# Order of the matmuls in the transposed projections: weight row outside, 128-column block inside

**Profile.** How to read it: one execution, slowest core, us unless ns; L and a number is a source line. 1 busy time by engine, 2 the same in 40 slices (tenths; PEclk the granted TensorE clock), 3 DMA queues, 4 the chain that set the end, 5 groups by cost and what they waited for, 6 DMA issues and landing times.

```text
span 1228.7 us, 15989 instructions
## 1 busy us (share of the span) xinstructions
PE 1217.5 (99%) x6164; PEld 1024.2 (83%) x6164; DVE 726.8 (59%) x873; ACT 558.1 (45%) x724; POOL 40.7 (3%) x47
## 2 busy tenths in 40 slices
PE   8999999999999999999999999999999999999997
PEld 7888888888888888888888888888888788887876
DVE  6654464464464464465465466665456577676776
ACT  6644334344343343343343346343445566473463
POOL 0000000000000000000000010000000000000000
PEclk9999999999999999999999999999999999999999
DMA  9955555555555555555555575655543345544522
GB/s 336 349 176 193 190 171 190 186 171 193 183 171 197 178 172 201 173 174 201 171 177 197 174 254 192 220 175 178 198 143 132 137 148 168 183 153 143 165 69 103
DMA packets 130094, 223.82 MB, mean 182 GB/s; under 512 B 7184, under 2 KB 40480, under 8 KB 129664
## 3 DMA queue, kind: packets, MB, share of 16 engines
q1 hardware_dynamic: 128032, 215.90, 52.4%
q0 software_dynamic: 1728, 7.10, 1.6%
q10 hardware_dynamic: 288, 0.18, 0.0%
HBM read 221.06 MB, written 2.10 MB: 182 GB/s over the span
## 4 chain that ended last, share of the span: by engine, by line
PE 96%; DMA 2%; issue 1%; SPq 0%; DVE 0%; ACT 0%; POOLq 0%; POOL 0%; DVEq 0%
PE acc L1114 23%; PE acc L1089 16%; PE acc L1091 16%; PE acc L1090 16%; PE acc L1115 12%; PE side L1255 2%; PE side L1338 2%; DMA w_raw<-in_ret_w_in 2%; PE side L1089 1%; PE side L1091 1%; PE side L1090 1%; PE side L1326 1%; PE side L1280 1%; PE side L1171 1%; PE side L1200 1%
## 5 line engine op out<-in xcount | busy, mean ns | idle before, releaser
L736 DVE TENSOR_TENSOR w_lo<-w_raw,w_hi 128x2048 fp32r<-128x2048 f32 x196 | 448.3, 2289 | 332.5 <-ACT w_hi L489 331.4
L489 ACT CAST w_hi<-w_raw 128x2048 fp32r<-128x2048 f32 x196 | 373.2, 1910 | 353.5 <-PE acc L1091 241.4
L1114 PE MATMUL acc<-hT,w_hi 128*128 128x512 f32 x1216 | 431.7, 399 | 0.0
L1115 PE MATMUL acc<-hT,w_lo 128*128 128x256 f32 x1216 | 340.3, 280 | 0.0
L1114 PEld LDWEIGHTS acc<-hT,w_hi 128*128 128x128 f32 x1216 | 228.2, 188 | 54.0 <-issue 0.6
L1115 PEld LDWEIGHTS acc<-hT,w_lo 128*128 128x128 f32 x1216 | 229.5, 189 | 0.7
L1089 PE MATMUL acc<-w_hi,hT 128*128 128x512 f32 x544 | 213.4, 392 | 2.4 <-DVE qT L786 2.4
L1091 PE MATMUL acc<-w_hi,hT 128*128 128x512 f32 x544 | 212.4, 390 | 0.0
L1090 PE MATMUL acc<-w_lo,hT 128*128 128x512 f32 x544 | 212.3, 390 | 0.0
L1089 PE MATMUL acc<-w_hi,yT_hi 128*128 128x512 f32 x320 | 125.6, 393 | 0.0
L1091 PE MATMUL acc<-w_hi,yT_lo 128*128 128x512 f32 x320 | 124.6, 389 | 0.0
(11 more groups left out here) (190 smaller groups left out, 882.4 us busy)
## 6 DMA issues: line engine op xcount, KB each, us to landing
w_raw<-in_ret_w_in SPq DMA_DIRECT2D x184, 512.0 KB, 4.3
w_raw<-in_nsa_w_in SPq DMA_DIRECT2D x112, 512.0 KB, 4.2
w_raw<-in_ret_w_out SPq DMA_DIRECT2D x64, 512.0 KB, 4.4
w_raw<-in_nsa_w_out SPq DMA_DIRECT2D x32, 512.0 KB, 4.7
w_raw<-in_ret_w_in SPq DMA_DIRECT2D x15, 256.0 KB, 5.6
res<-in_x SPq DMA_DIRECT2D x2, 1024.0 KB, 11.2
arena<-in_nsa_cmp_w_k POOLq DMA_DIRECT2D x1, 2048.0 KB, 11.0
arena<-in_nsa_cmp_w_v POOLq DMA_DIRECT2D x1, 2048.0 KB, 10.5
```

The lines of the kernel that those rows point to most:

```text
L489: act.copy(w_hi[:, s, :, :], w_raw[:, s, :, :]).then_inc(hi_done, 1)
L736: dve.tensor_tensor(w_lo[:, s, :, :], w_raw[:, s, :, :], w_hi[:, s, :, :].bitcast(F32), ALU.subtract).then_inc(lo_done, 1)
L1114: pe.matmul(parts[m][:, :], w_hi[:, s, i, w], hT[:, k, :, :], start=(k == 0), stop=False)
L1115: ins = pe.matmul(parts[m][:, 0:S], w_lo[:, s, i, w], hT[:, k, 0, :], start=False, stop=(k == KT - 1))
```

**Timings so far.**

- median of three runs: 1227.62 us
- profiled execution, from the first to the last instruction: 1228.7 us
- TensorE busy with matmuls: 1217.5 us, 99% of the span
- TensorE loading weights: 1024.2 us, 83%
- VectorE busy: 726.8 us, 59%
- ScalarE busy: 558.1 us, 45%
- mean granted TensorE clock: 0.998

**Task.**

```python
hn = rmsnorm(h, norm_g[i])
proj = hn @ w_in                       # layer 0: q | k | v | gate;  layer 1: q | 6 x kv | g | z
q, k, v, gate = jnp.split(proj, [RET_QK_W, 2 * RET_QK_W, 2 * RET_QK_W + RET_V_W], axis=-1)
...
y = jax.nn.silu(gate) * o
h = h + y @ w_out
```

**Patch.** In the first three chunks of a transposed group the two loops change places: the weight row `i` is outside, and the block `m` inside. A pair goes to the first bank, the next pair to the second, and so on round the four banks, four times. The matmuls are the same ones, with the same operands; each bank still sums its rows in the same order. The four waits for free banks stand at the four pairs of the first row. The fourth chunk (`s` = 3), which announces each finished block with `part_done`, keeps its order.

```diff
                 pe.wait_ge(lo_done, n + 1)
+                if s < RING - 1 and not between:
+                    for i in range(KPC):
+                        k = KPC * s + i
+                        for m in range(4):
+                            if k == 0:
+                                pe.wait_ge(*bank_free(m // 2, m % 2, uses[m // 2]))
+                            w = slice(m * P, (m + 1) * P)
+                            pe.matmul(parts[m][:, :], w_hi[:, s, i, w], hT[:, k, :, :], start=(k == 0), stop=False)
+                            ins = pe.matmul(parts[m][:, 0:S], w_lo[:, s, i, w], hT[:, k, 0, :], start=False, stop=False)
+                    ins.then_inc(chunk_done, 1)
+                    return
                 for m in range(4):
```

**Effect.** The kernel now needs 0.74% more time.

The changed kernel took 1237.32 us (median of 4 runs, 1236.98 to 1238.33), the kernel before 1227.67 us (median of 4): 9.65 us more, ratio 1.0074 with a 95% interval of 1.0062 to 1.0086. Forecast were 1237.9 us and slower.

What follows compares the result with a forecast made beforehand. TensorE was taken to bound the kernel. Opening-chunk waits of 5.2 + 1.8 + 2.8 + 0.5 = 10.3 us, with no change of pace and nothing back, gave 1227.6 + 10.3 = 1237.9 us, range 1233 to 1243.

Steps and rivals of the forecast that it cites:

- The bound: Whole kernel: TensorE busy 1217.5 of 1228.7 us, so after the first 32 us each microsecond it stands still counts.
- A change of bank costs nothing: Transposed chunks: changing bank after each pair leaves the pace at 346 to 353 ns; bounds +2.7 and -3.7 us.
- The waits in the opening chunks: Transposed groups' opening chunks: banks needed before their last reads end, so TensorE waits, 10.3 us in all.
- the term of the restart: At each bank wait: a bank is usable 0.22 us after VectorE's read ends; taken from one row.
- The three small terms: Three groups directly following another transposed one: reads end 1.02 us in, costing 0.18 us each, 0.5 us.
- Its lower bound: Opening chunks: if TensorE restarted at the read's very end, 13 waits x 0.22 us less, about 7.5 us lost.
- The profile's place: Whole kernel: profile's 1228.7 us is 1.1 us over the runs' median, so the loss was added to 1227.6 us.
- The clock rival: Three new waits of 1.4 to 1.8 us also lower TensorE's clock: 4.8 us on top, 1242.7 us; chance 0.10.
- third rival: Changed chunks: going round the banks shortens the pace, 13.7 us back, 1224.2 us; chance 0.06.
- fourth: Changed chunks: going round the banks lengthens the pace by 10 ns a pair, 9 us more, 1247 us; chance 0.08.
- The fifth: Opening chunks: banks free in time because VectorE reads them earlier, so 1227.6 us; chance 0.04.

Runs made afterwards that it cites:

- a smaller dose: Changed kernel, but the opening chunk takes two rows on banks 0 and 1, two on banks 2 and 3, and again: 1230.22 us, ratio 1.0016.
- a larger one: Changed kernel, but the first row of each opening chunk takes the banks in the order 3, 2, 1, 0: 1257.40 us, ratio 1.0229.

**Why the prediction was right.**

*The bound.* Right: TensorE had no slack after the first stretch, and 9.2 us of waits in the opening chunks became 9.65 us (7.6 to 10.6) in the runs. Some 0.1 us came back at one place, named below.

*A change of bank costs nothing.* Right, and now shown apart from the waits: the runs with the old opening chunk and with two banks at a time have medians within 0.1% of the kernel before with 38 and 57 chunks in turn.

*The waits in the opening chunks.* Right in cause, and in place but for one of the 14, which lost nothing; shown by removing them (two runs), by a smaller dose (1.9 us) and a larger one (29.0 us). The size was some 12% high, 10.3 against 9.2 us, most of it by the term of the restart. The 0.22 us from a read's end to a usable bank rested on one row, where the weight load began 0.12 us after the read; in the change it begins 0.05 us after it at all 21 waits for VectorE. With 0.15 us each head comes to 1.49 + 0.15 - 1.06 = 0.58 us, as measured where the pace stayed.

Why that one row was longer, the traces show. There TensorE waits for two things in front of one weight load, the chunk's parts (`lo_done`) and the bank. The trace has one of the two waits as an instruction of its own, of line 1082, which starts 0.04 us after the read's end, takes 51 ns and is not counted as busy; the weight load begins behind it. The run with the banks in the order 3, 2, 1, 0 has such places among the transposed chunks too, since it puts the wait for bank 3 next to that for `lo_done`. One of them, VectorE's read, the weight load and the low matmul of the pair:

```profile
787.05 0.42 DVE L786 TENSOR_TENSOR arena<-acc,stage 128x256 f32<-128x256 f32 x1 [0.98 <-ACT stage L544]
...
787.59 0.19 PEld L1113 LDWEIGHTS acc<-hT,w_hi 128*128 128x128 f32 x1 [1.30 <-issue]
...
787.93 0.28 PE L1114 MATMUL acc<-hT,w_lo 128*128 128x256 f32 x1
```

The read ends at 787.47 and the weight load begins 0.12 us later; the first matmul counts as one at 787.93 - 0.24 = 787.69, 0.22 us after the read. Of this run's 15 waits of weight loads for VectorE's reads ten have the separate instruction, and all ten begin after 0.12 us; the other five, and all 21 of the change, have none and begin after 0.05. So the 0.22 was read rightly but taken from a place with two waits to places with one. That rests on comparing places; no run changed the number of waits alone.

The three small terms, forecast at 0.18 us each, would be 0.11 with 0.15. The first came out at 0.12. The second, 0.05, also came out of its wait in the shorter pace; in the run with only the opening chunk new, where it did not, it grew by 0.13. The third, z of sparse group 1, left nothing: behind that chunk TensorE had waited some 0.3 us for VectorE before (between the starts 983.98 and 984.39, where 0.12 us is a matmul's turn), and the delay filled that wait. The prediction had counted nothing back there. Its lower bound counted 13 waits; there are 8 + 1 + 2 + 3 = 14 places, and without the three small ones 11 x 0.22 + 0.5 = 2.9 us, which is nearly the 2.8 that it took off.

*The profile's place.* The sum was added to the median of the runs and not to the span. That held: the profiled execution of before had reached head 1 2.3 us later than the one after, so that the spans alone would give 6.5 us.

*The rivals.* The clock rival was wrong for this change but its mechanism is real: with waits of 2.2 to 2.5 us the clock fell at two of three, and the chunks behind took 1.5 to 1.6 us longer; with the change's own, whose longest idle of the matmuls is 1.15 us, it stayed at 1.00. The rule of the Trainium skill, "TensorE: Matmul & The Clock Gate", section "A second HAM failure mode: psum-queue depth-cycling", thus did not show here: 57 chunks cycled through four banks at the full clock. The gain from going round the banks (third rival) and the loss from it (fourth) are both excluded by the runs without waits. The fifth, no effect, fell with the result.

*Not foreseen.* That the pace of the next chunks can change behind a wait. It moved 0.4 us here.

**What to carry to other kernels.**

Turning a loop over output blocks from outside to inside moves the first use of every bank to the front of the group; with one pair per bank, the whole group's evacuation must be over in three pairs' time, not in three quarters of a chunk. Before such a change, compare for each bank the end of its last read, counted from the group's start, with its new first need; the difference, and the restart of 0.15 us on top, is the price where the engine has no slack behind it. If the inner order is wanted for another reason, go round two banks at a time in the first chunk. It cost nothing here, because bank 2 was then first needed 2.8 us into the chunk and the last read of bank 3, the latest of all, ended after 2.64, ahead of its first need at 3.2.

**What the runs showed of the hardware.**

Alternating matmuls of 512 and 256 columns run in one of two paces, 346 to 347 or 353 to 354 ns a pair. Where transposed chunks follow each other without a stall, the pace mostly stays. In the two runs without bank waits (opening chunk in the old order, and round two banks) the list of paces by chunk is that of before; in the change it flips behind waits, in either direction. The order of the banks has no part in it. Taking the same matmuls two and two gives 348 or 349 ns in all chunks but the one that holds the weighted values. What the two paces are was not settled; the runs show only that they hang on the alternation and on what stood before.

A wait for a bank costs more than its length: the weight load begins 0.05 us after VectorE's read ends, and the pair behind it stands 0.34 us apart and not 0.24, which together makes 0.15 us. Where a second wait stands in front of the same weight load, it begins after 0.12 us, and the sum is 0.22.

The clock fell to the lower level behind idle stretches of TensorE of 2.83, 2.53, 2.43 and 2.19 us, and not behind one of 2.22 or any of up to 1.67 in these ten profiles. The two of about 2.2 us went different ways, so the length alone does not decide.
